# The first expert pair's rows gathered in two parts, and the slot weights moved behind the first gate product

## The edit

The slot table of tiles 0 to 3 alone now gives the first pair's indices (`first_idx`), and the first gather goes by them. The rows of tile 4 that belong to the first pair are added by a product of the tile, still in SBUF, with a one-hot matrix (`own_hot`). The first pair's rows have a buffer of their own, `u2T[0]`, where `g_fin` lies too, and `g_fin` is loaded once the first up product is done, ahead of the second pair's gather on GpSimd. The product that gives the slot weights stands behind the first gate product.

```diff
-           ("ffn_turn", NT - 1), ("logits", NT - 1), ("table", 0, NT - 1), ("pick_group", NT - 1),
+           ("ffn_turn", NT - 1), ("logits", NT - 1), ("table", 0, NT - 1), ("pick_group", NT - 1), ("first_rows", 0),
            ("pick_first", NT - 1), ("pick_second", NT - 1), ("ranks", NT - 1), ("place_tile", NT - 1),
-           ("hots", NT - 1, NT), ("table", NT - 1, NT), ("slots", 0), ("weights", 0)):
+           ("last_rows", 0), ("hots", NT - 1, NT), ("table", NT - 1, NT), ("slots", 0), ("weights", 0)):
...
# TensorE
+            def last_rows(_):
+                rows = xg.rearrange("s (p k) -> s k p", k=KD)
+                own = u2[(NT - 1) % 2].rearrange("s (p k) -> s k p", k=KD)
+                wait_drained(pe, NITEM - 2)
+                wait_drained(pe, NITEM - 1)
+                pe.wait_ge(S["xg_in"], 16)
+                for k in range(KD):
+                    m = pe.transpose(pj[:, k // 4, (k % 4) * P:(k % 4 + 1) * P], rows[:, k, :], ident)
+                m.then_inc(S["xt2_ps"], 1)
+                pe.wait_ge(S["own_r"], 1)
+                for k in range(KD):
+                    m = pe.matmul(za[:, k // 4, (k % 4) * P:(k % 4 + 1) * P], own[0:DEC, k, :], own_hot[0:DEC, :],
+                                  start=True, stop=True)
+                    if k % 4 == 3:
+                        m.then_inc(S["own_ps"], 1)
...
-            pe.wait_ge(S["routed"], 2)
-            turn_rows(0, 0)
-            gate(0, (0, 0), 0)
-            expert_pair(0, 0, ahead=(1, 0), behind=0)
-            expert_pair(1, 1, ahead=(0, 1), behind=1)
+            gate(0, (0, 0), 2)
+            weights(0)
+            expert_pair(0, 2, ahead=(1, 0), behind=0)
+            expert_pair(1, 0, ahead=(0, 1), behind=1)
...
# ScalarE
+            def first_rows_in():
+                act.wait_ge(S["xt2_ps"], 1)
+                act.activation(xT[2], pj[:, :, :].rearrange("p b (k l) -> p (b k) l", k=4), ACT.Copy
+                               ).then_inc(S["xt0_in"], 1)
+                act.wait_ge(u2_out[1], 32)
...
# VectorE
+            def first_rows(_):
+                dve.wait_ge(S["early_ps"], 1)
+                dve.tensor_scalar(first_idx, zb[:, 0, 0:1], float(TOK0), None, ALU.add).then_inc(S["early_in"], 1)
+
+            def last_rows(_):
+                t = NT - 1
+                link(dve.tensor_scalar(own_place, col[:, t, :], 0.0, 2.0 * P, ALU.is_gt, ALU.mult))
+                link(dve.tensor_tensor(own_place, own_place, place[:, t, :], ALU.add))
+                link(dve.tensor_scalar(own_hot, iota_pf, own_place[:, 0:1], None, ALU.is_equal))
+                dve.scalar_tensor_tensor(out=own_hot, in0=iota_pf, scalar=own_place[:, 1:2], in1=own_hot,
+                                         op0=ALU.is_equal, op1=ALU.add).then_inc(S["own_r"], 1)
...
+            def first_rows_in():
+                dve.wait_ge(S["xt0_in"], 1)
+                for q, done in enumerate(("xt2_a", "xt2_d")):
+                    dve.wait_ge(S["own_ps"], q + 1)
+                    v = xT[2][:, 4 * q:4 * q + 4, :]
+                    dve.tensor_tensor(v, v, za[:, q, :].rearrange("p (k l) -> p k l", k=4), ALU.add
+                                      ).then_inc(S[done], 1)
...
# GpSimd
-            pool.wait_ge(S["lg_ps"], NT)
-            pool.dma_start(g_fin, a["g_final"].rearrange("(o d) -> o d", o=1).partition_broadcast(P)
-                           ).then_inc(S["gains_in"], 16)
             pool.wait_ge(S["pj_full"], NITEM)
             pool.memset(xg, 0.0).then_inc(S["pool_c"], 1)
             pool.wait_ge(S["pool_c"], cnt[0] + 1)
-            pool.wait_ge(S["routed"], 1)
             for s in range(2):
-                pool.wait_ge(u2_out[s], 16 * ((NT + 1 - s) // 2))
+                pool.wait_ge(u2_out[s], 32)
+            pool.wait_ge(S["early_in"], 1)
...
             expert_pair(0, (0, 0), before=False)
+            pool.wait_ge(S["up_done"], 1)
+            pool.dma_start(g_fin, a["g_final"].rearrange("(o d) -> o d", o=1).partition_broadcast(P)
+                           ).then_inc(S["gains_in"], 16)
+            pool.wait_ge(S["routed"], 1)
+            pool.wait_ge(u2_out[(NT - 1) % 2], 48)
             expert_pair(1, (1, 0))
```

More of the change, by code:

```diff
@@ L518, in trunk_and_experts @@
         take(-cut[0] % 8)
+        own_hot = at(take(P), P)
         slot_hot = region("slot_hot", take(NT * P), NT * P)
@@ L528, in trunk_and_experts @@
         y_off = take(D)
-        xT, gate_t = [xT, at(u2_off, KD, P)], [gate_t, at(u2_off + D, DE)]
+        xT, gate_t = [xT, at(u2_off, KD, P), u2T[0]], [gate_t, at(u2_off + D, DE), at(u2_off + D, DE)]
         w_g = [at(wexp_off, 2 * KD, DE), at(take(2 * KD * DE), 2 * KD, DE)]
@@ L585, in trunk_and_experts @@
         tab = tiny(NPC).bitcast(I32)
+        first_idx = tiny(1).bitcast(I32)
+        own_place = tiny(2)
         slot_tok = tiny(NPC)
@@ L611, in trunk_and_experts @@
         names = """
-            route_ps route_in routed mix_high mix_rest vp_in consts gain_in ut_u ut_h pack_r high_sum_r up0_in high_r rest_r v_rest_p wdt_r
+            early_ps early_in own_r own_ps xt0_in total_ps route_ps route_in routed mix_high mix_rest vp_in consts gain_in ut_u ut_h pack_r high_sum_r up0_in high_r rest_r v_rest_p wdt_r
             gb_zero par_in kp_in k_out sq_r sqs_r xg_r ssq_r var_r std_r xs_ps ut_r pj_full pj_act pj_dve
@@ L1204, in expert_pair @@
                         pe.wait_ge(S["hidt_r"], i)
-                    turn_rows(i + 1, 1 - spare)
+                    else:
+                        pe.wait_ge(S["routed"], 2)
+                    turn_rows(i + 1, max(1 - spare, 0))
                 if behind > 0:
@@ L1210, in expert_pair @@
                     pe.wait_ge(S["gate_mul"], i + 1)
-                    gate(i + 1, ahead, 1 - spare)
+                    gate(i + 1, ahead, max(1 - spare, 0))
                 pe.wait_ge(S["hid_r"], i + 1)
@@ L1240, in ranks @@
                 pe.matmul(oa[:, cols], u_strict, hot_sum[:, t, :], start=True, stop=False)
-                m = pe.matmul(oa[:, cols], ones, tile_base[:, t, :], start=False, stop=True)
+                pe.matmul(oa[:, cols], ones, tile_base[:, t, :], start=False, stop=True).then_inc(S["route_ps"], 1)
                 if t == NT - 1:
-                    m = pe.matmul(oa[:, NT * NE:(NT + 1) * NE], ones, tile_base[:, NT, :], start=True, stop=True)
-                m.then_inc(S["route_ps"], 1)
+                    pe.matmul(ms[:, 512 - NE:512], ones, tile_base[:, NT, :], start=True, stop=True
+                              ).then_inc(S["total_ps"], 1)
             def table(lo, hi):
@@ L1250, in table @@
                     m = pe.matmul(zb[:, 0, 0:EPAIRS], place_hot[:, c, :], col_hot[:, c, :], start=c == 0,
-                                  stop=c == 2 * NT - 1)
-                if hi == NT:
-                    m.then_inc(S["route_ps"], 1)
+                                  stop=c == 2 * NT - 1, skip_group_check=True)
+                m.then_inc(*((S["route_ps"], 1) if hi == NT else (S["early_ps"], 1)))
+            def last_rows(_):
[13 more added lines that the diff above has]
+                        m.then_inc(S["own_ps"], 1)
             def weights(_):
@@ L1271, in _ @@
             steps = {f.__name__: f for f in (dt_turn, att_scores, att_after, att_values, ssm_turn, lru, ssd_decay,
-                                             ssd_mix, ssd_turn, ffn_turn, logits, ranks, table, weights, x_mean)}
+                                             ssd_mix, ssd_turn, ffn_turn, logits, ranks, table, last_rows, x_mean)}
             x_mean(0)
@@ L1288, in _ @@
             with pe.Fori(1, EPAIRS // 2 - 1) as ii:
[L1289 to L1292, removed]
+                expert_pair(2 * ii, 1, ahead=(1, ii))
+                expert_pair(2 * ii + 1, 0, ahead=(0, ii + 1))
+            expert_pair(EPAIRS - 2, 1, ahead=(1, EPAIRS // 2 - 1))
+            expert_pair(EPAIRS - 1, 0, last=True)
             with ExitStack() as more:
@@ L1605, in routing @@
                 act.activation(for_exp, for_exp, ACT.Exp).then_inc(S["fexp"], 1)
+            def first_rows_in():
[3 more added lines that the diff above has]
+                act.wait_ge(u2_out[1], 32)
             def gate(i, spare):
                 act.wait_ge(S["xt2_ps"], i + 1)
-                act.activation(xT[spare][:, 0:KD // 2, :], oa[:, :].rearrange("p (k l) -> p k l", k=4), ACT.Copy
-                               ).then_inc(S["xt2_a"], 1)
+                if spare == 2:
+                    first_rows_in()
+                else:
+                    act.activation(xT[spare][:, 0:KD // 2, :], oa[:, :].rearrange("p (k l) -> p k l", k=4), ACT.Copy
+                                   ).then_inc(S["xt2_a"], 1)
                 act.wait_ge(S["gate_done"], i + 1)
@@ L1625, in expert_pair @@
                 if ahead:
-                    gate(i + 1, 1 - spare)
+                    gate(i + 1, max(1 - spare, 0))
                 act.wait_ge(S["hidt_ps"], i + 1)
@@ L1700, in _ @@
```

(29 more changed lines are left out.)

## The computation

```python
def hier_moe(u, w_rg, b_rg, w_re, b_re, w_eg, w_eu, w_ed):
    uf = u.reshape(-1, D_MODEL)
    ...
    top_v, top_i = lax.top_k(e_in, TOP_K)
    gate = jax.nn.softmax(top_v, axis=-1) * jnp.take_along_axis(p_group, g_sel[:, None], axis=1)
    e_flat = (g_sel[:, None] * EXPERTS_PER_GROUP + top_i).reshape(-1)
    ...
    def run_block(args):
        xb, e = args
        return (jax.nn.silu(xb @ w_eg[e]) * (xb @ w_eu[e])) @ w_ed[e]
    ...
    out = jnp.zeros((T, D_MODEL), jnp.float32).at[t_buf].add(y_buf.astype(jnp.float32) * w_buf[:, None])
```

## Baseline

| what | value |
| --- | --- |
| median of 3 runs | 1174.6 us |
| profiled execution | 1171.33 us, its span 1169.5 us |
| TensorE busy | 1095.3 us (94%) |
| VectorE busy | 539.4 us (46%) |
| ScalarE busy | 325.5 us (28%) |
| GpSimd busy | 212.3 us (18%) |
| HBM read | 258.50 MB |

### Its profile

The page is one execution under the profiler, slowest core; times in us unless marked ns, Lnnn a source line. Parts: engine busy times, 40 slices in busy tenths (PEclk is TensorE's granted clock), DMA queues, the critical chain, the costliest instruction groups (busy, mean ns, idle before and its releaser), DMA issues.

```text
span 1169.5 us, 16574 instructions
## 1 busy us (share of the span) xinstructions
PE 1095.3 (94%) x6582; PEld 772.7 (66%) x6582; DVE 539.4 (46%) x984; ACT 325.5 (28%) x544; POOL 212.3 (18%) x219
## 2 busy tenths in 40 slices
PE   5999999999999999999999679999999999898997
PEld 4799777779888899999999533344333343333343
DVE  6523877762366645534435822333333333232336
ACT  4313444353466444334331201111111111110113
POOL 3000332424223365532210000000000000000000
PEclk9999999999999999999999769999999999999999
DMA  6232111110311112142273569999999999999992
GB/s 265 64 124 79 51 54 55 55 50 24 122 55 55 56 63 83 64 153 91 73 294 130 227 267 430 385 425 427 427 429 427 427 428 428 428 426 428 427 417 94
DMA packets 32642, 263.39 MB, mean 225 GB/s; under 512 B 4896, under 2 KB 5024, under 8 KB 19520
## 3 DMA queue, kind: packets, MB, share of 16 engines
q1 hardware_dynamic: 27376, 250.36, 52.9%
q0 software_dynamic: 2784, 6.44, 1.5%
q10 hardware_dynamic: 2416, 5.69, 1.3%
HBM read 258.50 MB, written 7.64 MB: 228 GB/s over the span
## 4 chain that ended last, share of the span: by engine, by line
PE 65%; DMA 22%; DVE 8%; issue 2%; ACT 2%; SPq 0%; POOL 0%; DVEq 0%; ACTq 0%; POOLq 0%
DMA arena<-in_w_expert_up 21%; PE za L1172 13%; PE pj L810 12%; PE pj L811 11%; PE pj L812 11%; PE zb L1187 3%; PE pj L844 2%; DVE arena L1939 1%; PE zb L954 1%; PE zb L1058 1%; PE pj L816 1%; PE pj L817 1%; PE ms L1095 1%; PE oa L982 1%; PE za L1034 1%
## 5 line engine op out<-in xcount | busy, mean ns | idle before, releaser
L1172 PE MATMUL za<-arena 128*64 128x512 f32 x1024 | 231.0, 605 | 24.1 <-DMA arena<-in_w_expert_up 22.2
L810 PE MATMUL pj<-u_high_r,ring_r 128*128 128x288 f32 x736 | 223.3, 303 | 0.1
L811 PE MATMUL pj<-u_rest_r,ring_r 128*128 128x288 f32 x736 | 216.7, 294 | 0.0
L812 PE MATMUL pj<-u_high_r,ring_r 128*128 128x288 f32 x736 | 216.7, 294 | 0.0
L1172 PEld LDWEIGHTS za<-arena 128*64 128x64 f32 x1024 | 73.2, 139 | 172.9 <-issue 139.3
L810 PEld LDWEIGHTS pj<-u_high_r,ring_r 128*128 128x128 f32 x736 | 138.1, 188 | 12.9 <-issue 10.9
L811 PEld LDWEIGHTS pj<-u_rest_r,ring_r 128*128 128x128 f32 x736 | 138.2, 188 | 0.6
L812 PEld LDWEIGHTS pj<-u_high_r,ring_r 128*128 128x128 f32 x736 | 138.0, 188 | 0.0
L1776 DVE TENSOR_TENSOR ring_r<-ring,ring_r 128x1024 fp32r<-128x1024 f32 x62 | 78.1, 1265 | 89.7 <-ACT ring_r L1348 89.7
L1187 PE MATMUL zb<-arena 128*64 128x512 f32 x512 | 113.6, 595 | 3.8 <-DVE arena L2279 1.4
L1187 PEld LDWEIGHTS zb<-arena 128*64 128x64 f32 x512 | 36.2, 137 | 74.2 <-issue 71.4
(11 more groups left out here) (445 smaller groups left out, 1983.5 us busy)
## 6 DMA issues: line engine op xcount, KB each, us to landing
arena<-in_w_expert_gate SPq DMA_DIRECT2D x32, 2048.0 KB, 26.6
arena<-in_w_expert_down SPq DMA_DIRECT2D x32, 2048.0 KB, 17.0
arena<-in_w_expert_up SPq DMA_DIRECT2D x29, 2048.0 KB, 18.0
ring<-in_unit_tiles SPq DMA_DIRECT2D x62, 512.0 KB, 3.3
arena<-in_w_expert_up SPq DMA_DIRECT2D x4, 1024.0 KB, 17.4
x_flat<-in_x_cols SPq DMA_DIRECT2D x4, 512.0 KB, 7.3
ring<-in_v_tiles SPq DMA_DIRECT2D x2, 1024.0 KB, 8.1
arena<-in_unit_tiles SPq DMA_DIRECT2D x4, 512.0 KB, 3.3
```

Source lines behind the costliest of these rows:

```text
L810: pe.matmul(out, left[0], right[0], start=k == 0, stop=False)
L811: pe.matmul(out, left[0], right[1], start=False, stop=False)
L812: return pe.matmul(out, left[1], right[0], start=False, stop=k == last - 1)
L1172: m = pe.matmul(za[j * BLK:(j + 1) * BLK, b, :], xT[spare][:, k, j * BLK:(j + 1) * BLK], w[:, j * KD + k, :], start=k == 0, stop=k == KD - 1)
```

## Expected

The prediction took TensorE's wait for the second gather to dry up a nearly full weight stream with no spare rate to catch up. Its terms, -1 +12 +2 -2, gave about +11 us: 1185.5 us, range 1179 to 1192.

## Timing with the edit

New time over old: 1.0181, so slower.

The changed kernel takes 1198.51 us (median of 4 runs, 1196.77 to 1199.62) against 1174.62 us: 23.9 us slower. The ratio of all fast runs is 1.0181, with a 95% interval of 1.0161 to 1.0201, which puts the loss at 19 to 24 us; the two medians alone give 1.0203, at the upper end. The profiled execution took 1199.62 us, its span is 1197.8 us.

What follows compares the result with a forecast made beforehand.

Steps and rivals of the forecast that it cites:

- the main cause: GpSimd works in order: second pair's gather waits for first up product and gain's load; TensorE idles some 12 us.
- the gain at the first gate product: Where routing hands over to the experts: earlier first gather starts the first gate product at 680 to 686, gaining 1 to 2 us.
- the credit for slack: Before the third up product: TensorE's slack absorbs about 2 us of the delay.
- The idle time: TensorE before the second gate product: some 12 us, from 1.5 us of issue and 10.7 us of gather flight.
- The clock: After its idle time TensorE may resume at a lower clock; 2 us in the sum.
- the one-hot path: Between first gather and first gate product: one-hot products and two additions put about 2 us behind the gather.
- The slot weights: Before the first up product: add about 1 us, so up is done near 700 to 701, as before.
- the other side: Second gather lands in 5.2 us, backlog hides it, earlier first gate product leaves 1171 us; chance of faster 0.07.

## Review

### Why the prediction had the direction right and the size wrong

The forecast was 1185.5 us, 11 us slower, with a range of 1179 to 1192; measured were 1198.51, 23.9 slower. It named the main cause and undersized it. Of its other terms, the gain at the first gate product came out as a loss, and the credit for slack did not last.

- **The main cause: GpSimd's order.** GpSimd issues in order. With the wait for the first up product and the load of the final gain ahead of it, the second pair's gather goes out at 710.25 us, and TensorE waits 17.3 us for its rows. Moving the gather ahead of the wait and the gain, and changing nothing else, brought the kernel from 23.9 to 6.3 us over the kernel before; the order alone, put into the kernel before, cost 17.4 us (1193.09 us). The Trainium skill, "PSUM — Partial Sum Buffer", section "Engine vs sequencer instructions", calls GpSimd's queue strictly first in, first out. The trace agrees: nothing of GpSimd passes the wait of 33.70 us.
- **The idle time was mis-sized.** The forecast put TensorE's wait at some 12 us, from 1.5 us of issue and the median flight of 10.7. Measured were 17.3, because the flight was 15.2 (and the issue 1.9). The forecast named the gain's 512 KB ahead in the same queue and gave them no time. With the gain behind the gather the flight was 11.0 us, the wait 12.3, which is the forecast's own figure, and the kernel 5.3 us faster by the medians: that was the missing term.
- **The clock was sized about rightly.** The forecast allowed 2 us for it. While TensorE waited, the granted clock fell to 0.50, the lower of its two levels (1.2 and 2.4 GHz); from 725.5 to 737.5 us it was 0.72 on average. The gate product took 8.97 us instead of 7.09, and the turning and copying ahead of it 2.9 instead of 2.1, together 2.7 us.
- **The first gate product failed in its sign.** It was to start 1 to 2 us sooner, and started 2.3 us later. The gather went out 7.0 us sooner but flew 10.4 us beside the weight loads, where it flew 5.15 before, so its rows came only 1.8 us sooner. Then the forecast gave the one-hot path 2 us. Its product ran at a granted clock of 0.50 and took 4.19 us by itself (16 instructions of 0.26 us), and from rows to gate product it was 7.0 us instead of 3.0. The gain did not follow from the forecast's own terms either: 7 us sooner, a flight of 10.7 instead of 5.15 and 2 us behind it make half a microsecond later. It also took the old flight to be alone, but the queues still carried 396 GB/s for about its first 2 us. With the weight loads held, the gather flew 4.37 us. Without the one-hot path, and with the second gather moved ahead in both kernels, the kernel was about 4 us faster by the medians.
- **The slot weights** were given 1 us ahead of the up product, and took 1.29. From the start of the first gate product to the end of the up product it was 17.1 us, against 16.9 before. With the later gate product, the up product ended 2.5 us later than before, not at the same point.
- **The slack gave nothing that lasted.** The forecast let TensorE's slack absorb 2 us. The delay was 22.5 us at the end of the second gate product (2.5, 17.3 and 2.7) and 20.2 at the start of the third up product, so 2.3 were absorbed there. But the weight stream took them back: at 766 to 774 us it ran dry again, its share of the queues 0.42. From then on it ran at its full rate, as it did before, and nothing was caught up: at the up product of the last pair but one the delay was 22.1 us. By the estimate from the bytes moved, the stream stood still for 34.0 us in the first 400 us behind the router, against 14.3; these 19.7 us stand in the result.
- **A late product at a lower clock** was in no term. That up product of the last pair but one (1130.79 us) took 8.78 us at a granted clock of 0.81, after a wait of 2.52 us for its weights. Before, after a wait of 2.53, it took 7.09. This is 1.7 of the 23.8 us in the profiled execution. Whether the change brings it about is not shown: with the order alone put into the kernel before it took 7.09, after a wait of 2.52.

The chance that was given to the other side, a second gather that flies 5.2 us and hides behind the backlog, did not come about: it flew 15.2 us, and 11.0 even with the gain's load behind it.

### What to carry to other kernels

Before a load is moved behind a wait, look at what stands behind it on the engine that issues it: here the wait for a load that nobody needs before the end held up a gather that TensorE needed at once, and this order alone cost 17.4 us, where the whole change cost 23.9. A transfer that is issued earlier does not land earlier by as much when it starts amid a full stream; take its flight from rows with the same company: here 7.0 us of earlier issue left 1.8 us of earlier landing. Where a stream of weights runs at its full rate to the end, look for what keeps it from starting its next load: here it stood still for 19.7 us more than before, and none of it was made up.

### What the runs showed that was not expected

- A gather of one pair's rows took 4.1 to 5.7 us with the queues free or a weight load beside it about to end, 10.4 to 12.2 beside the weight loads, and 14.8 to 15.8 with the gain's 512 KB just ahead of it in GpSimd's queue as well (the first three or four gathers of each run).
- Holding back loads that were not yet needed, so that the first gather had the queues to itself, was no loss. With the second gather moved ahead in both, the kernel took 1178.71 us with the loads held, 1.9 over the kernel before, and 1181.95 without, 6.3 over. The first gate product then started 16.6 us behind the router product, where it was 22.8 with the loads beside it.
- Eight f32 one-hot products (64x128 by 64x128) show as 16 instructions and took 4.19 us at a granted clock of 0.50, more than twice the eight turnings beside them at the same clock (1.94 us).
